# A two-layer decoder trunk on one core: the memory is turned without its norm, and the expert units and the end are put in another order

**Trace summary.** How to read it: one execution, slowest core, us unless ns; L and a number is a source line. 1 busy time by engine, 2 the same in 40 slices (tenths; PEclk the granted TensorE clock), 3 DMA queues, 4 the chain that set the end, 5 groups by cost and what they waited for, 6 DMA issues and landing times.

```text
span 1636.8 us, 22067 instructions
## 1 busy us (share of the span) xinstructions
PE 1570.8 (96%) x7740; PEld 1326.5 (81%) x7740; DVE 1285.9 (79%) x1500; ACT 1087.4 (66%) x1408; POOL 52.9 (3%) x90
## 2 busy tenths in 40 slices
PE   7999999998989997999999999999999999999996
PEld 7898888887988886788888888888888887887884
DVE  5955445445798645899899899999989999999996
ACT  6555444445566644778777777778778777778774
POOL 1100000000000000003000000000000000000100
PEclk9999999999999998999999999999999999999998
DMA  9535454553420435796999999999999999999992
GB/s 377 191 144 190 170 192 179 213 197 141 157 102 26 164 133 232 276 366 272 373 380 374 374 379 367 378 375 375 373 377 364 379 383 371 364 391 361 412 392 85
DMA packets 66588, 464.51 MB, mean 284 GB/s; under 512 B 7376, under 2 KB 7520, under 8 KB 12384
## 3 DMA queue, kind: packets, MB, share of 16 engines
q1 hardware_dynamic: 62160, 447.98, 71.6%
q0 software_dynamic: 4096, 14.69, 2.3%
q10 hardware_dynamic: 272, 1.05, 0.2%
HBM read 457.91 MB, written 5.78 MB: 283 GB/s over the span
## 4 chain that ended last, share of the span: by engine, by line
PE 56%; issue 36%; DVE 6%; POOL 1%; ACT 1%; POOLq 0%; DVEq 0%; ACTq 0%
PE ps L314 53%; DVE buf_b L1063 3%; PE ps L1442 1%; DVE w_lo L298 1%; PE ps L1275 1%; POOL stat L405 0%; PE ps L1560 0%; POOL row L375 0%; DVE buf_c L972 0%; POOL stat L402 0%; ACT w_hi L291 0%; DVE buf_b L934 0%; PE ps L1551 0%; PE ps L1508 0%; ACT buf_a L611 0%
## 5 line engine op out<-in xcount | busy, mean ns | idle before, releaser
L298 DVE TENSOR_TENSOR w_lo<-raw,w_hi 128x1024 fp32r<-128x1024 f32 x838 | 982.2, 1220 | 198.6 <-ACT w_hi L291 197.8
L291 ACT ACTIVATE w_hi<-raw 128x1024 fp32r<-128x1024 f32 x838 | 843.2, 1057 | 319.0 <-PE ps L314 310.5
L314 PE MATMUL ps<-w_hi,xt_hi 128*128 128x512 f32 x1552 | 613.0, 395 | 0.8 <-DVE xt_lo L1091 0.5
L314 PE MATMUL ps<-w_lo,xt_hi 128*128 128x512 f32 x1552 | 605.7, 390 | 0.0
L314 PE MATMUL ps<-w_hi,xt_lo 128*128 128x512 f32 x1552 | 604.1, 389 | 0.0
L314 PEld LDWEIGHTS ps<-w_lo,xt_hi 128*128 128x128 f32 x1552 | 291.2, 188 | 62.2
L314 PEld LDWEIGHTS ps<-w_hi,xt_hi 128*128 128x128 f32 x1552 | 291.4, 188 | 61.7 <-issue 3.7
L314 PEld LDWEIGHTS ps<-w_hi,xt_lo 128*128 128x128 f32 x1552 | 291.7, 188 | 58.4
L314 PE MATMUL ps<-w_hi,hn_hi 128*128 128x512 f32 (+1 forms) x304 | 117.4, 386 | 3.1 <-DVE hn_lo L840 1.7
L314 PE MATMUL ps<-w_lo,hn_hi 128*128 128x512 f32 (+1 forms) x304 | 116.6, 384 | 0.0
L314 PE MATMUL ps<-w_hi,hn_lo 128*128 128x512 f32 (+1 forms) x304 | 116.6, 384 | 0.0
(11 more groups left out here) (223 smaller groups left out, 1020.3 us busy)
## 6 DMA issues: line engine op xcount, KB each, us to landing
raw<-stream SPq DMA_DIRECT2D x419, 1024.0 KB, 7.0
row<-rows POOLq DMA_DIRECT2D x10, 512.0 KB, 4.6
y_rows<-buf_b POOLq DMA_DIRECT2D x7, 512.0 KB, 9.0
buf_b<-mem SPq DMA_DIRECT2D x2, 1024.0 KB, 6.0
res<-x SPq DMA_DIRECT2D x1, 1024.0 KB, 17.2
buf_a<-stream SPq DMA_DIRECT2D x1, 1024.0 KB, 6.8
buf_v<-stream SPq DMA_DIRECT2D x1, 1024.0 KB, 8.8
buf_b<-stream SPq DMA_DIRECT2D x1, 1024.0 KB, 4.8
```

The source lines that it names most:

```text
L291: nc.scalar.activation(w_hi[:, r % SPLIT, o], source(u, early)[:, o], ACT.Copy).then_inc(s_hi, 1)
L298: ins = nc.vector.tensor_tensor(w_lo[:, r % SPLIT, o], source(u, early)[:, o], w_hi[:, r % SPLIT, o].bitcast(F32), ALU.subtract)
L314: mm = nc.tensor.matmul(out_ap, lhs, rhs, start=start and i == 0, stop=stop and i == 2)
```

**Timings so far.**

- median of 3 runs: 1639.54 us (1637.14 to 1639.54)
- the profiled execution, its own time: 1638.62 us
- its span in the profile: 1636.8 us
- mean granted TensorE clock: 0.987 of full speed
- TensorE matmul busy: 1570.8 us, 96%
- VectorE busy: 1285.9 us, 79%
- ScalarE busy: 1087.4 us, 66%
- GpSimd busy: 52.9 us, 3%
- HBM traffic over the span: 283 GB/s
- between 800 and 1600 us: TensorE busy 794.86 of 800 us, VectorE 734.13, ScalarE 626.03, 377 GB/s

**Computes.**

```python
D_MODEL, SEQ, MEM_LEN, DEPTH = 1024, 256, 256, 2
HEADS, D_FF, N_EXPERTS, TOP_K = 4, 3584, 8, 2          # float32 throughout

mem_n = rms_norm(mem, mem_norm_g)                      # x*rsqrt(mean(x*x)+eps)*g, per row
for i in range(DEPTH):
    hn = rms_norm(x, mix_pre_g[i])
    y = pool_mixer(hn, ...) if i == 0 else conv_module(hn, ...)
    x = x + rms_norm(y, mix_post_g[i])
    y = mem_cross_attention(rms_norm(x, xa_pre_g[i]), mem_n, wq[i], wkv[i], wo[i])
    x = x + rms_norm(y, xa_post_g[i])
    hn = rms_norm(x, ffn_pre_g[i])
    y = swiglu(hn, ...) if i == 0 else moe_swiglu(hn, ...)
    x = x + rms_norm(y, ffn_post_g[i])

# mem_cross_attention:  kv = mem_n @ wkv; k, v = kv[:, :D], kv[:, D:]; softmax(q k^T / 16) v @ wo
# moe_swiglu: for the 8 experts, sum of gate[:, e] * ((silu(h Wg) * (h Wu)) @ Wd), top 2 of 8 per token
```

**Patch.** The memory is turned by plain transposes, before its norm is known. The row norms scale the results instead: ScalarE scales the value tiles by a number per partition as it copies them, and VectorE (not ScalarE as before) copies the key tiles and multiplies them by a row of norms, which TensorE makes once with a matrix of ones and the diagonal and VectorE copies from PSUM. ScalarE's first function table is asked for before the memory is waited for, and the three row loads on GpSimd's queue go out after the memory's norm. In the experts, the last down unit of an expert moves behind the gate and up units of the next expert's first step, ahead of the transposes; the copies of the finished rows, the stash and the order of the stream follow. At the end the branch on overflowing experts is read before the last rows are split, and the sum of squares of each half waits for its own half.

```diff
-            i = RING * u[0] + u[1] - (moe + PER_FFN - STASH) if early else -1
-            return i if i >= 0 else None
+            i = RING * u[0] + u[1] - (moe + PER_FFN - 1 - STASH) if early else -1
+            return i if 0 <= i < STASH else None
...
             return q + STEPS * (E * p) + STEPS * e + r // RING, r % RING
+
+
+        def expert_units(p, e, first):
+
+            return (moe_unit(p, e, 0), 4) if first else (moe_unit(p, e, -1), 5)
...
                 sp.wait_ge(s, count)
-                n = moe + PER_FFN - STASH + i
+                n = moe + PER_FFN - 1 - STASH + i
                 sp.dma_start(stash[i], stream[n:n + 1, :, :].rearrange("a p n -> p (a n)")).then_inc(s_stash[i], 16)
...
                 u = unit(moe + PER_FFN - RING + k)
-                if k < RING - STASH:
+                if k < RING - 1 - STASH or k == RING - 1:
                     load(sp, u, moe + PER_FFN - RING + k)
...
                                     pattern=[[-1, P]], channel_multiplier=1).then_inc(s_const, 1)
-            for i in range(ROW_SLOTS):
-                load_row(i)
             nc.gpsimd.affine_select(out=upper[:, :], in_=ones[:, :], compare_op=ALU.is_gt, fill=0.0, base=0,
...
             root_inverse("mem")
+            for i in range(ROW_SLOTS):
+                load_row(i)
             root_inverse("mix0")
...
-            def chunks_out(turn, gain_name, bank0=4, high=xth):
-
-                for c in range(NC):
+            def chunks_out(turn, gain_name, bank0=4, high=xth, chunks=range(NC)):
+
+                for c in chunks:
                     act.wait_ge(s_turn, NC * TURN[turn] + (c | 1) + 1)
...
-            def chan_result(dst, s_mine, n0, between=None):
+            def chan_result(dst, s_mine, n0):
                 for c in range(NC):
-                    if c == NC // 2 and between is not None:
-                        between()
                     ahead(n0 + c // 2 + 1 + SPLIT)
...
                 act.wait_ge(s_used, U[name] + 2)
+                act.wait_ge(s_inv, STAT["mem"] + 1)
                 for b in range(NB):
-                    nc.scalar.copy(buf_v[:, b, n * NT:n * NT + NT], ps[:, bank0 + b, :]).then_inc(s_vc, 1)
-
-            def key_pair_out(name, c0, bank0):
-
-                act.wait_ge(s_used, U[name] + 1)
-                for c in range(2):
-                    nc.scalar.copy(buf_k[:, c0 + c, :], ps[:, bank0 + c, 0:S]).then_inc(s_kc, 1)
+                    nc.scalar.activation(buf_v[:, b, n * NT:n * NT + NT], ps[:, bank0 + b, :], ACT.Copy,
+                                         scale=stat[:, 2, STAT["mem"], b:b + 1]).then_inc(s_vc, 1)
...
             act.wait_ge(s_const, 1)
-            act.wait_ge(s_mem, 16)
+            nc.scalar.activation(silu_at[:, :], eps[:, :], ACT.Square).then_inc(s_tab, 1)
+            act.wait_ge(s_col, 16)
+            chunks_out("mem", "mem", chunks=range(2))
+            ahead(1)
+            chunks_out("mem", "mem", chunks=range(2, NC))
             statistics("mem", tok_b, tok_a)
-            act.wait_ge(s_col, 16)
-            ahead(1)
-            chunks_out("mem", "mem")
             ahead(SPLIT)
...
-            chan_result(buf_k, s_kc, U["k0"], mixer_input)
+            ahead(U["k0"] + 2 + SPLIT)
+            mixer_input()
+            ahead(U["k0"] + 4 + SPLIT)
             pooled_high()
...
                     split_hi(act, plus(u0, 3))
-                    if before is not None:
-                        y_first(*before)
                     split_hi(act, plus(u0, 4))
...
                     split_hi(act, plus(u0, 5))
+                    if before is not None:
+                        split_hi(act, plus(u0, 6))
+                        y_first(*before)
                     return (j, par, sems[1], sems[2], dst, src)
...
-                wait_used(act, moe_unit(p, e + 1, 0), 1)
+                wait_used(act, moe_unit(p, e + 1, 4), 1)
                 act.wait_ge(s_yw, 16 * ((E - 1) * p + e + 2))
...
                 def expert(e, first, final=False):
-                    u0 = moe_unit(p, e, 0)
+                    u0, second = expert_units(p, e, first)
                     j0 = E * STEPS * p + STEPS * e
                     if not (first and p == 0):
-                        for k in range(SPLIT):
+                        for k in range(0 if first else 1, SPLIT):
                             split_hi(act, plus(u0, k))
...
                     for j in range(1, STEPS):
-                        step(j0 + j, j % 2, plus(u0, 6 * j - 2), False, False,
+                        step(j0 + j, j % 2, plus(u0, second + 6 * (j - 1)), False, False,
                              last=E * p + e + 1 if j == STEPS - 1 and not final else None,
...
                 expert(E - 1, False, True)
-                y_high(p)
...
             with act.If(flag > 0):
+                y_high(0)
                 experts(1)
-            act.wait_ge(s_fin0, 1)
-            statistics("post_ffn1", acc, tok_b)
+            y_high(flag)
+            for b in range(NB):
+                act.wait_ge(s_acc, flag * 8 + (6 + 2 * b))
+                nc.scalar.activation(tok_b[:, b, :], acc[:, b, :], ACT.Square,
+                                     accum_out=stat[:, 0, STAT["post_ffn1"], b:b + 1]).then_inc(s_sq, 1)
...
-            def chunks_rest(xt, gain_name, bank0=4, high=xth, low=xtl):
-                for c in range(NC):
+            def key_pair_out(used, c0, bank0):
+
+                dve.wait_ge(s_used, used + 1)
+                for c in range(2):
+                    nc.vector.tensor_tensor(buf_k[:, c0 + c, :], ps[:, bank0 + c, 0:S], mem_norm, ALU.mult).then_inc(s_kc, 1)
+
+            def chunks_rest(xt, gain_name, bank0=4, high=xth, low=xtl, chunks=range(NC)):
+                for c in chunks:
                     dve.wait_ge(s_xth, NC * XT[xt] + (c | 1) + 1)
...
+            dve.wait_ge(s_const, 2)
+            dve.wait_ge(s_col, 16)
+            chunks_rest("mem", "mem", chunks=range(2))
+            ahead(1)
+            chunks_rest("mem", "mem", chunks=range(2, NC))
+            ahead(2)
             root_inverse("mem")
-            dve.wait_ge(s_const, 2)
             norm_diagonal("mem", 1)
-            dve.wait_ge(s_col, 16)
-            ahead(1)
-            chunks_rest("mem", "mem")
             ahead(SPLIT)
...
             norm_diagonal("mix0", 0)
+            dve.wait_ge(s_nr, 1)
+            nc.vector.tensor_copy(mem_norm, ps[:, 3, 0:S]).then_inc(s_nrow, 1)
+            dve.wait_ge(s_nrow, 1)
+            key_pair_out(U["k0"], 0, 4)
+            key_pair_out(U["k0"] + 1, 2, 6)
             dve.wait_ge(s_rh, 1)
...
                 src = dst
+                if g == 1:
+                    key_pair_out(U["k0"] + 2, 4, 4)
             dve.wait_ge(s_row[0], 16)
...
                 nc.vector.tensor_tensor(p_c, p_c, pool_a[:, c, PAD:PAD + S], ALU.subtract).then_inc(s_pd, 1)
+            key_pair_out(U["k0"] + 3, 6, 6)
             ahead(U["v0a"] + 2)
...
-            hidden_lo(*step(0, 0, unit(U["ffn"]), True, True))
+            first_hidden = step(0, 0, unit(U["ffn"]), True, True)
+            key_pair_out(U["k1c"], 4, 0)
+            hidden_lo(*first_hidden)
             with dve.Fori(0, STEPS // 2) as i:
...
+            key_pair_out(U["k1d"], 6, 4)
             root_inverse("mix1")
...
-                wait_used(dve, moe_unit(p, e + 1, 0), 1)
+                wait_used(dve, moe_unit(p, e + 1, 4), 1)
                 dve.wait_ge(s_yw, 16 * ((E - 1) * p + e + 2))
...
                 def expert(e, first, final=False):
-                    u0 = moe_unit(p, e, 0)
+                    u0, second = expert_units(p, e, first)
                     j0 = E * STEPS * p + STEPS * e
                     if not (first and p == 0):
-                        for k in range(SPLIT):
+                        for k in range(0 if first else 1, SPLIT):
                             split_lo(dve, plus(u0, k))
...
                             between = partial(slot_rows, E * p + e + 1)
-                        step(j0 + j, j % 2, plus(u0, 6 * j - 2), False, False,
+                        step(j0 + j, j % 2, plus(u0, second + 6 * (j - 1)), False, False,
                              last=E * p + e + 1 if j == STEPS - 1 and not final else None,
...
                 expert(E - 1, False, True)
+
+            def finish(p):
+
                 y_low(p)
...
                 combined(p, 1, 0)
-                dve.wait_ge(s_acc, 8 * (p + 1))
+                dve.wait_ge(s_acc, p * 8 + 8)
...
             with dve.If(flag > 0):
+                finish(0)
                 experts(1)
-            nc.vector.memset(over[:, :], 0.0).then_inc(s_fin0, 1)
+            finish(flag)
             add_to_residual("post_ffn1", acc, 9, tok_c, s_fin)
...
-                k = {"mem": 1, "mix0": 0, "mix1": 0, "mem_again": 1}.get(name)
+                k = {"mix0": 0, "mix1": 0}.get(name)
                 for b in range(NB):
-                    if name in XN:
```

(62 more changed lines are left out.)

**Outcome.** Faster: a run takes 0.5% less time than it did.

The changed kernel takes 1630.61 us (median of 5 runs, 1629.44 to 1632.60) against 1639.54 us before (5 runs, 1637.09 to 1639.61): 8.9 us less, ratio 0.995 with a 95% interval of 0.9939 to 0.9961. The forecast was 1625.6 us, within 1621 to 1631.5. A lead is the time by which the changed kernel reaches a point earlier.

A forecast was written before the change was run, and what follows sets the result against it. TensorE was taken to bound nearly the whole kernel, stopping only at the head, expert changes and end. Gains of 2.6 + 6.7 + 4.6 = 13.9 us off 1639.5 gave 1625.6 us, range 1621 to 1631.5 us.

The forecast's parts named there:

- 2.6 at the head: Head: first product starts 3.6 us earlier, row of norms gives back about 1 us; 2.6 us left.
- 6.7 in the experts: Experts: a moved down unit covers TensorE's seven waits, 6.0 us in all; with the restart of its queue 6.7 us.
- 4.6 at the end: End: branch read ahead and squares overlapping the other half's sum start the residual's last operations about 4.6 us earlier.
- nothing is added: Experts: weights are only reordered, so the new order adds no work; no cost was put in the sum.
- TensorE's seven waits for the first hidden tile of an expert: Experts, 760 to 1600 us: waits for VectorE's product, 6.0 us in all, each covered by a 2.7 us down unit.
- a danger that would hold back every weight unit: Experts and head: VectorE, busy 734 of 800 us in the experts, falls behind; near 1644 us, chance 0.02 for slower.
- The transfers were not the limit: Experts: TensorE, not the transfers, sets the pace.
- the forecast 13.5: Head: first product starts near 13.5 us instead of 17.15, after the first weight unit's split behind two turned chunks.
- The row of norms: Head: its matmuls and the wait for its copy give back about 1 us.
- The term put at nothing: Head: VectorE's added key work has slack, so it costs nothing in the sum.
- stops only once per expert change and at the end: Whole kernel: after the start TensorE's matmuls follow one another, stopping only at the head, each expert change and the end.

**Why the prediction was right in its direction and too large in its size.**

**What the time is made of.** The forecast was 13.9 us less: 2.6 us at the head, 6.7 in the experts and 4.6 at the end. The kernel became 8.9 us faster in the medians and 8.0 us in the two profiled executions. The two main causes are each shown by putting one part back: with the old end alone the kernel took 1634.05 us, 3.4 us more, and with the old order of the expert units alone 1633.92 us, 3.3 us more. In the traces they are 3.95 and 3.1 us. The head and all stages up to the experts together give 0.9 us.

**The end: mechanism right, 4.6 us forecast, 3.95 us measured.** The branch read ahead and the squares of one half beside the sum of the other took away VectorE's 3.8 us of idle time. What is missing lies in the step that I had not looked at: GpSimd's first operation on the mean squares took 1.17 us (1621.17 to 1622.34), where it had taken 0.19 us. It now meets VectorE's multiplication of two SBUF tiles, which ends at 1619.93 + 2.36 = 1622.29 us. In the kernel before, GpSimd's operation started only 0.12 us before that multiplication ended (1630.10 and 1630.22 us). The Trainium skill, "GPSIMD Engine Reference", section "Key points", says that GpSimd shares its SBUF interfaces with VectorE and contends with VectorE instructions that read two SBUF inputs; the traces agree: it took 1.17 us in all five profiles with the new end, where it starts over 1 us before the multiplication ends, and 0.19 us in both with the old one.

**The experts: the wait was right, "nothing is added" was wrong.** The forecast took TensorE's seven waits for the first hidden tile of an expert, 6.0 us in all, as wholly covered by the down unit moved there, and put their removal at 6.7 us. They went, but the lead grew by only 3.1 us. VectorE takes its instructions in order: it still stands 1.98 us at the product of the hidden tile, and the low parts of the next units stand behind it. At one change the high parts of the next unit were ready at 783.18 us, and their low parts began at 784.56 us, behind the product. Before, TensorE stopped meanwhile and VectorE had time to recover; now TensorE goes on and meets low parts that are not ready, 13 times, 4.3 us. With the second half of the copy of an expert's finished rows, 0.69 us a change, moved from VectorE to ScalarE, the waits fell to 1.1 us, the lead grew by 5.7 us, and the kernel took 1627.6 us. The 5.7 us and the 1.1 us left make about the 6.7 us forecast. So the failed step was the reading of VectorE's load: I named it as a danger that would hold back every weight unit and end slower than before, and put nothing for it in the sum; it cost 2.6 us by the leads and 3.0 us by the medians, in the few microseconds around each change. The transfers were not the limit, as forecast.

**The head: 2.6 us forecast, 0.6 us left when the dense stage begins.** The first product started at 12.8 us, earlier than the forecast 13.5. But one term was missing and one was put at nothing. The missing one is the clock: TensorE's idle stretch between the turn and the product, 3.05 us, is followed by the lower clock, and the two key units took 13.17 us where they had taken 11.71. With TensorE kept on matmuls of zeros in that stretch the granted clock stayed at 1.00, the two units took 12.01 us, and the kernel took 1629.54 us. Whether the zeros keep the clock up or bring it up is open, as the 16 passes of the turn ahead of them already took 3.65 us, and those of the second turn 1.66 us. The Trainium skill, "TensorE: Matmul & The Clock Gate", Part 1, says that half rate is the default and activity releases it; the trace agrees, as the clock fell to 0.50 behind the idle stretch and stayed at 1.00 behind the zeros. The row of norms cost 1.1 us, as forecast (from 25.97 to 27.09 us). The term put at nothing is VectorE's added key work, of which the forecast said that it has slack: TensorE waited 1.1 us near 48 us for a low part behind VectorE's pooling and key tiles. With the key tiles copied plainly by ScalarE that wait was gone.

**What I did not see at all, one of each sign.** The forecast said that TensorE, after the start, stops only once per expert change and at the end. The trace of the kernel before shows more stops: TensorE is busy for 88.69 of the 100 us from 400 on and for 34.44 of the 40 us from 600 on, and it stops for 1.7 us near 148 us. This last stop the change made longer. A key pair on VectorE just ahead of the dense stage lengthens TensorE's stop there from 1.7 to 2.4 us, and the clock then falls for some microseconds: the lead goes from +0.60 to -1.61 us. With the zeros in the head and the key tiles copied by ScalarE without their norm the kernel took 1625.7 us, and neither the longer stop nor the drop was there. The longer stop is VectorE's key pair. That it brings the drop is likely, but not shown: one of the five executions with the longer stop had no drop, and near 598 us, at stops that no edit touched, six profiles have a drop and one has none. Ahead of all these stops TensorE does transposes (3.65 us of them in the head, 1.91 us at the dense stage), and no run tells whether they have a part in the drop. In the other direction, the second turn of the memory, in the dense stage, is half as long, 16 passes of TensorE for 32, as the rows on the two ways of turning show, the kernel before first:

```profile
L1275 PE MATMUL ps<-ln_row,buf_b x64: 271/275/551, 11.1 to 386.4; 128*128 128x128 f32 x64
```
```profile
L1303 PE MATMUL ps<-ident,buf_b x32: 272/347/448, 6.1 to 386.2; 128*128 128x128 f32 x32
```

Each is for two turns (duration in ns at least, median and at most). From the second turn's first pass to the next product are 3.49 us before (382.94 to 386.43 us) and 1.66 us after (384.55 to 386.21 us). These 1.83 us are most of the 2.35 us by which the lead grows between 164 and 424 us.

**In all:** 0.86 us up to the experts, 3.09 in them and 3.95 at the end are 7.90 us, the difference of the two spans. The forecast sum of 13.9 us was 5.0 us too large. That 1630.61 us still lies within 1621 to 1631.5 us is owed to the width of the range and to gains that were not in the sum, not to its terms for the head and the experts.

**What to carry to other kernels.**

When a stop of the pacing engine is filled with other work, ask what the other engines did during that stop. An engine that runs in order, stands behind the same event and is busy nine tenths of the time used it to catch up, and it may need its small jobs moved away before the stop is really gone. An earlier start that leaves the matmul engine idle in between can be worth less than its lead: here the products behind the idle stretch ran at the lower clock for 3.0 to 5.8 us in each of four profiles. And the end of a kernel, where nothing runs in parallel, pays for its branch and for each operation that all others wait for: 3.4 us came from moving a branch and a wait.

**What was not expected of the hardware.**

- After 3.05 us of idle TensorE the products ran for some 0.8 us at 0.12 us a matmul and only then at 0.21; the granted clock fell to 0.50 for about 3.5 us, and the products stood 0.21 us apart from 13.62 to 17.22 us. The drop comes a while after the idle stretch.
- With the old end put back, and with the row copy on ScalarE, the matmuls at the same place also ran 0.21 us apart, until about 19 and 18 us, while the granted clock stands at 1.00 in those rows. At the very start of the work, too (the turn in the kernel before, at 11 us), the passes are 0.21 us apart at a granted clock of 1.00. Here the distance of the matmuls tells the clock more surely than the record does.
- GpSimd's operation on 128 x 2 numbers takes 0.19 us while VectorE stands idle (24.38 us of the kernel before) and 1.17 us beside VectorE's multiplication of two SBUF tiles, and then ends 0.05 us after it.
- A turn of float32 by an identity in transpose mode is one pass per block, by a diagonal of norms as a plain float32 matmul it is two: 16 and 32 passes for the second turn, in 1.66 and 3.49 us up to the next product.
